# Four shared pairs of buffers for the rounded and low parts of U and V, and the first two U tiles taken beside the query projection

### What is the reference?

```
q = h @ wq                      # 384 x 1024 @ 1024 x 2048: the "query units", 16 of 128 columns
s = q . subkeys                 # scores; per head, the 16 best of 128 keys on each side
g = softmax(16 best sums)       # picked experts and their gates
act = gelu(h . U[idx])          # U: 16384 x 1024
y = sum over picks of g * act * V[idx]   # V: 16384 x 1024
```

### What was edited?

UHI, ULO, WHI and WLO become one set, BHI and BLO, of four pairs of buffers, for U tiles and V tiles alike. The rounding of U tile t now waits for TensorE to finish tile t-4, where it was t-2; the same for V tiles. Loops go by four tiles. UT, EHI, ELO, the raw buffers and the order of the loads stay as they are. The first two U tiles are transposed right behind the low part of the last query unit, rounded ahead of the last evacuation (and so ahead of the scores), and their low parts follow on GpSimd. The first V tile is no longer rounded there, but at the end of the U tiles together with the second. In the V loop VectorE now takes the low part of V tile t+1 ahead of ELO of tile t+1.

```diff
@@ -377,6 +377,18 @@
                 step(i, 0)
                 step(i, 1)
+        def s_quads(eng, first, count, step):
+
+            assert first % 4 == 0
+            if count >= 4:
+                with eng.Fori(first // 4, (first + count) // 4) as i:
+                    for j in range(4):
+                        step(2 * i + j // 2, j % 2, j)
+            for t in range((first + count) // 4 * 4, first + count):
+                step(t // 2, t % 2, t % 4)
+
+        BHI, BLO = [*UHI, *WHI], [*ULO, *WLO]
+
         NORM_BANK = (2, 0, 2, 0, 2)
...
@@ -672,10 +684,10 @@
                 pool.tensor_tensor(zg, out[:, 0:T], zg, ALU.subtract).then_inc(s_pm, 1)
                 pool.wait_ge(s_pm, g + 1)
             pool.sem_inc(s_ulo, 2)
-            with pool.Fori(0, LAYERS * P // 2) as i:
-                for k in range(2):
-                    pool.wait_ge(s_uhi, 2 * i + k + 1)
-                    pool.tensor_tensor(ULO[k][:, :], UT[:, k, :], UHI[k][:, :].bitcast(F32), ALU.subtract).then_inc(s_ulo, 1)
+            with pool.Fori(0, LAYERS * P // 4) as i:
+                for j in range(4):
+                    pool.wait_ge(s_uhi, 4 * i + j + 1)
+                    pool.tensor_tensor(BLO[j][:, :], UT[:, j % 2, :], BHI[j][:, :].bitcast(F32), ALU.subtract).then_inc(s_ulo, 1)
         @block.scalar
...
@@ -865,7 +880,19 @@
                     act.wait_ge(s_nkv, 32)
                 hi(f"wq{l}", 0, 1)
                 norm(2 * l + 1)
-                his(f"wq{l}", to_view(QT, f"wq{l}", 0), fresh=True)
+
+                def u_hi(i, k, j):
+                    g = P * l + 2 * i + k
+                    act.wait_ge(s_tr, g + 1)
+                    if l or isinstance(i, int) and i > 0 or not isinstance(i, int):
+                        act.wait_ge(s_S, g - 1)
+                    nc.scalar.activation(BHI[j][:, :], UT[:, k, :], ACT.Copy).then_inc(s_uhi, 1)
+
+                def first_u():
+                    u_hi(0, 0, 0)
+                    u_hi(0, 1, 1)
+
+                his(f"wq{l}", to_view(QT, f"wq{l}", 0), fresh=True, behind=first_u)
                 def copy_scores(tile):
                     g = TT * l + tile
...
@@ -875,19 +902,13 @@
                     nc.scalar.activation(SC[:, :, :].rearrange("p (a b) c -> p a (b c)", a=4), PS[:, 3:7, :], ACT.Copy)\
                         .then_inc(s_scc, 1)
-                def u_hi(i, k):
-                    g = P * l + 2 * i + k
-                    act.wait_ge(s_tr, g + 1)
-                    act.wait_ge(s_S, g + 1)
-                    nc.scalar.activation(UHI[k][:, :], UT[:, k, :], ACT.Copy).then_inc(s_uhi, 1)
-
                 def gelu(i, k):
                     act.wait_ge(s_S, P * l + 2 * i + k + 3)
                     act.wait_ge(s_sst[k], 16 * (P // 2 * l + i + 1))
                     nc.scalar.activation(GEL[:, k, :], PS[:, k, 0:T], ACT.Gelu).then_inc(s_gel, 1)
-                def s_step(i, k):
-                    u_hi(i + 1, k)
+                def s_step(i, k, j):
+                    u_hi(i + 1, k, (j + 2) % 4)
                     gelu(i, k)
                 def gates(half, turn, group):
...
@@ -902,12 +923,10 @@
                 gelu_table()
                 copy_scores(0)
-                u_hi(0, 0)
-                u_hi(0, 1)
                 at = 0
                 def s_steps_beside(first, count):
                     for t in range(first, first + count):
-                        s_step(t // 2, t % 2)
+                        s_step(t // 2, t % 2, t % 4)
                         for row, part in turns_beside(l, t):
                             if part == 3:
                                 next_mod_row(row)
...
@@ -939,15 +958,16 @@
                 for half in range(HALVES):
                     if half == 1:
                         picks_out(TT - 1)
-                    with act.Fori(0, TURNS) as i:
-                        for k in range(2):
-                            s_step(at // 2 + i, k)
+                    with act.Fori(0, TURNS // 2) as i:
+                        for j in range(4):
+                            k = j % 2
+                            s_step(at // 2 + 2 * i + j // 2, k, j)
                             if half >= 2 and k == 0:
                                 act.wait_ge(s_gst[half % 2], 16 * PIECES * ((HALVES - half % 2) // 2 * l + half // 2))
-                            gates(half, i, 2 * k)
-                            gates(half, i, 2 * k + 1)
+                            gates(half, 2 * i + j // 2, 2 * k)
+                            gates(half, 2 * i + j // 2, 2 * k + 1)
                     at += 2 * TURNS
-                s_tiles(act, at, S_REST - 2, s_step)
+                s_quads(act, at, S_REST - 2, s_step)
                 def w_hi(i, k):
...
@@ -957,16 +977,31 @@
                     nc.scalar.activation(EHI[k][:, :], SIN_[:, k, :], ACT.Copy).then_inc(s_whi, 1)
                 v = f"v{l}"
+
+                def v_hi(i, k, j, first=False):
+
+                    act.wait_ge(raw_in[k], filled(v, i))
+                    if first:
+                        act.wait_ge(s_S, P * (l + 1) + 2 * i + k - 1)
+                    else:
+                        act.wait_ge(s_unit, UNIT0[v] + 2 * i + k - 1)
+                    nc.scalar.activation(BHI[j][:, :], RAW[:, k, :], ACT.Copy).then_inc(s_hi, 1)
+
+                def v_step(i, k, j, first=False):
+
+                    w_hi(i, k)
+                    v_hi(i + k, 1 - k, (j + 1) % 4, first)
+
+                v_hi(0, 0, 0, first=True)
+                v_hi(0, 1, 1, first=True)
                 w_hi(0, 0)
                 gelu(P // 2 - 1, 0)
                 gelu(P // 2 - 1, 1)
-                with act.Fori(0, P // 2 - 1) as i:
-                    w_hi(i, 1)
-                    hi(v, i, 1)
-                    w_hi(i + 1, 0)
-                    hi(v, i + 1, 0)
+                v_step(0, 1, 1, first=True)
+                v_step(1, 0, 2, first=True)
+                v_step(1, 1, 3)
+                s_quads(act, 4, P - 5, v_step)
                 w_hi(P // 2 - 1, 1)
-                hi(v, P // 2 - 1, 1)
                 if l == 0:
                     hi("c_in", 0, 0)
                 for tile in range(TT):
...
@@ -1232,16 +1267,16 @@
                         ins = nc.tensor.transpose(PS[:, 7, q * P:q * P + P], src, IDENT[:, :])
                     ins.then_inc(s_ptr, 1)
-                def s_tile(i, k):
+                def s_tile(i, k, j):
                     g = P * l + 2 * i + k
                     pe.wait_ge(s_ulo, g + 3)
                     pe.wait_ge(s_gel, g + 1)
                     for c_ in range(KC):
                         cols = slice(c_ * P, c_ * P + P)
-                        nc.tensor.matmul(PS[:, k, 0:T], UHI[k][:, cols], HH[:, c_, :], start=c_ == 0, stop=False)
-                        nc.tensor.matmul(PS[:, k, 0:T], UHI[k][:, cols], HL[:, c_, :], start=False, stop=False)
-                        ins = nc.tensor.matmul(PS[:, k, 0:T], ULO[k][:, cols], HH[:, c_, :], start=False, stop=c_ == KC - 1)
+                        nc.tensor.matmul(PS[:, k, 0:T], BHI[j][:, cols], HH[:, c_, :], start=c_ == 0, stop=False)
+                        nc.tensor.matmul(PS[:, k, 0:T], BHI[j][:, cols], HL[:, c_, :], start=False, stop=False)
+                        ins = nc.tensor.matmul(PS[:, k, 0:T], BLO[j][:, cols], HH[:, c_, :], start=False, stop=c_ == KC - 1)
                     ins.then_inc(s_S, 1)
                 def gates(half, turn, k):
...
@@ -1256,17 +1291,17 @@
                                                    OH1[k][:, tok, :], start=True, stop=True)
                         ins.then_inc(s_gm, 1)
-                def v_tile(i, k, first=False, last=False):
+                def v_tile(i, k, j, first=False, last=False):
                     t = 2 * i + k
                     pe.wait_ge(s_wlo, P * l + t + 1)
                     pe.wait_ge(s_lo, UNIT0[f"v{l}"] + t + 3)
                     for tile in range(TT):
                         tok = slice(tile * P, tile * P + P)
-                        for q, (e, w) in enumerate(((EHI, WHI), (EHI, WLO), (ELO, WHI))):
+                        for q, (e, w) in enumerate(((EHI, BHI), (EHI, BLO), (ELO, BHI))):
                             for half in range(2):
                                 ins = nc.tensor.matmul(PS[:, 2 + 2 * tile + half, :], e[k][:, tok],
-                                                       w[k][:, 512 * half:512 * half + 512],
+                                                       w[j][:, 512 * half:512 * half + 512],
                                                        start=first and q == 0, stop=last and q == 2)
                         if last and tile + 1 < TT:
                             ins.then_inc(s_vtile, 1)
...
@@ -1297,20 +1332,18 @@
                 for half in range(HALVES):
                     if half == 1:
                         turn_picks(TT - 1)
-                    with pe.Fori(0, TURNS) as i:
-                        for k in range(2):
```

(85 more changed lines are left out.)

### Where does the old version spend its time?

The page is one execution under the profiler, slowest core; times in us unless marked ns, Lnnn a source line. Parts: engine busy times, 40 slices in busy tenths (PEclk is TensorE's granted clock), DMA queues, the critical chain, the costliest instruction groups (busy, mean ns, idle before and its releaser), DMA issues.

```text
span 3082.1 us, 51618 instructions
## 1 busy us (share of the span) xinstructions
PE 2916.7 (95%) x15772; PEld 2616.0 (85%) x15772; DVE 2020.7 (66%) x3636; ACT 1213.7 (39%) x1639; POOL 660.5 (21%) x293
## 2 busy tenths in 40 slices
PE   4778899999999999999998989999999989999998
PEld 2646889999999978888888889999999988888886
DVE  2333478888889755555556546999989855555555
ACT  2223333333555533333333343343455533333333
POOL 0210044545443400000000003555444330000000
PEclk8859999999999999999999999999999999999999
DMA  6523377776577777777763335555467777777774
GB/s 204 149 78 89 102 213 207 219 218 184 155 204 209 223 217 225 225 224 226 224 211 91 107 95 149 168 162 176 140 190 208 205 219 220 226 224 225 226 223 138
DMA packets 508675, 569.94 MB, mean 185 GB/s; under 512 B 46584, under 2 KB 456468, under 8 KB 508564
## 3 DMA queue, kind: packets, MB, share of 16 engines
q1 hardware_dynamic: 508276, 568.43, 62.2%
q10 hardware_dynamic: 288, 0.13, 0.0%
HBM read 466.05 MB, written 102.37 MB: 184 GB/s over the span
## 4 chain that ended last, share of the span: by engine, by line
issue 65%; PE 19%; POOL 12%; DMA 1%; SPq 1%; POOLq 0%; DVE 0%; ACT 0%; ACTq 0%
PE PS L1268 17%; POOL ULO L678 11%; DMA MODR<-in_mod_w_dram 1%; POOL AR L665 0%; PE PS L1063 0%; POOLq L675 0%; PE PS L1002 0%; DMA RAW<-in_a_out_w_dram 0%; SPq L448 0%; PE PS L1018 0%; DMA RAW<-in_peer_v_dram 0%; PE PS L1093 0%; POOL AR L670 0%; PE PS L1094 0%; PE PS L1095 0%
## 5 line engine op out<-in xcount | busy, mean ns | idle before, releaser
L678 POOL TENSOR_TENSOR ULO<-UT,UHI 128x1024 fp32r<-128x1024 f32 x256 | 630.4, 2463 | 1727.0 <-ACT UHI L882 1727.0
L1242 PE MATMUL PS<-HH,UHI 128*128 128x384 f32 x2048 | 702.5, 343 | 23.8 <-POOL ULO L678 23.8
L1585 DVE STREAM_TRANSPOSE UT<-URAW 128x1024 f32<-128x1024 f32 x256 | 566.9, 2215 | 186.4 <-POOL ULO L678 73.4
L1244 PE MATMUL PS<-HH,ULO 128*128 128x384 f32 x2048 | 688.4, 336 | 0.0
L1243 PE MATMUL PS<-HL,UHI 128*128 128x384 f32 x2048 | 687.7, 336 | 0.0
L882 ACT ACTIVATE UHI<-UT 128x1024 fp32r<-128x1024 f32 x256 | 271.0, 1060 | 731.5 <-PE PS L1244 697.3
L1420 DVE TENSOR_TENSOR WLO<-RAW,WHI 128x1024 fp32r<-128x1024 f32 x322 | 394.3, 1225 | 245.5 <-ACT WHI L767 244.5
L1268 PE MATMUL PS<-WHI,EHI 128*128 128x512 f32 x1536 | 473.7, 390 | 5.1 <-DVE WLO L1420 5.1
L1268 PE MATMUL PS<-WHI,ELO 128*128 128x512 f32 x1536 | 473.5, 389 | 0.0
L1268 PE MATMUL PS<-WLO,EHI 128*128 128x512 f32 x1536 | 473.4, 389 | 0.0
L1242 PEld LDWEIGHTS PS<-HH,UHI 128*128 128x128 f32 x2048 | 387.8, 189 | 38.4 <-issue 20.1
(11 more groups left out here) (185 smaller groups left out, 2844.3 us busy)
## 6 DMA issues: line engine op xcount, KB each, us to landing
URAW<-in_peer_u_dram SPq DMA_DIRECT2D x1024, 128.0 KB, 3.1
RAW<-in_peer_v_dram SPq DMA_DIRECT2D x256, 512.0 KB, 4.2
gelu_dram<-GEL SPq DMA_DIRECT2D x256, 192.0 KB, 2.0
AR<-gates_dram SPq DMA_DIRECT2D x128, 384.0 KB, 3.6
SIN_<-gelu_dram SPq DMA_DIRECT2D x256, 192.0 KB, 3.2
gates_dram<-AR SPq DMA_DIRECT2D x80, 512.0 KB, 3.5
MODR<-in_mod_w_dram SPq DMA_DIRECT2D x24, 1024.0 KB, 5.6
MODR<-in_mod_w_dram SPq DMA_DIRECT2D x96, 256.0 KB, 3.4
```

The costliest lines, as they stand in the source:

```text
L678: pool.tensor_tensor(ULO[k][:, :], UT[:, k, :], UHI[k][:, :].bitcast(F32), ALU.subtract).then_inc(s_ulo, 1)
L1242: nc.tensor.matmul(PS[:, k, 0:T], UHI[k][:, cols], HH[:, c_, :], start=c_ == 0, stop=False)
L1244: ins = nc.tensor.matmul(PS[:, k, 0:T], ULO[k][:, cols], HH[:, c_, :], start=False, stop=c_ == KC - 1)
L1585: V.transpose(UT[:, k, :].rearrange("p (c b e) -> p c b e", c=KC, b=4), URAW[:, k, :, :].rearrange("p b (j c) -> p c b j", c=KC)).then_inc ...
```

### How fast was the old version?

| | |
|---|---|
| time before, median of 3 | 3074.09 us |
| span of the profiled execution | 3082.1 us |
| busy: PE / PEld | 2916.7 us (95%) / 2616.0 us (85%) |
| busy: DVE / ACT / POOL | 2020.7 us (66%) / 1213.7 us (39%) / 660.5 us (21%) |
| PE waits for POOL's ULO, all U tiles | 23.8 us in 10 waits |
| PE waits for DVE's WLO in the V stages (L1268) | 5.1 us in 2 waits |
| transfer of one V tile (512 KB), issue to landing | 4.2 us, median |
| mean granted TensorE clock | 0.969 |

### What was expected?

It took TensorE to bound the kernel where the change acts, so only its idle time could come back: 13 us at the U tile starts plus 8 us from other waits, 3074 - 21 = 3053 us, range 3045 to 3067.

### Faster or slower?

New time over old: 1.0386, so slower.

| | before | after |
|---|---|---|
| time, median | 3074.74 us (3073.1 to 3081.41, 4 runs) | 3225.41 us (3191.14 to 3253.15, 4 runs) |
| ratio | | 1.0386, 95% interval 1.0364 to 1.0407 |
| span of the profiled execution | 3082.1 us | 3197.0 us |

The kernel became slower, by 3.9%. In 9 of 19 executions the kernels with four shared pairs took another 53 to 73 us, which none of 16 with two pairs did and no run here explains, so the ratios leave these out (3198.81 and 3191.14 us remain of the four above), and only the V stages are read from a profile of such an execution.

The account below looks back on a forecast made before the run.

Parts of the forecast that it names:

- The gain in the U tiles: U stages, both layers: less TensorE idling for ULO, 13 us at the tile starts plus 8 us elsewhere, 21 us.
- the starts of the U tiles: First U tile after the scores, each layer: TensorE goes straight into tile 0, saving 6.5 us per layer, 13 us for both.
- 5.3 us of idle time: Start of the U tiles: TensorE's wait for the first ULO, begun only after the scores are copied, goes; 5.3 us per layer.
- 2.5 us of clock: First U tile: about 18 matmuls no longer run 0.32 us apart but 0.18 us, saving 2.5 us per layer.
- The charge of 1.3 us: Before the scores: ScalarE rounds tile 1 ahead of the last evacuation, delaying the scores by some 1.3 us per layer.
- The eight waits outside the starts: TensorE's other waits for ULO, among U tiles and at the U stages' end: about 8 of 13.2 us come back.
- The V tiles give nothing: V tiles: no gain; TensorE waited for WLO only 5.1 us, hanging on the third V tile's load, still issued late.
- The prediction's way to the other side: V loop: load, rounding, low part chain over two tiles, 0.2 us too long, loses 26 us, about 3080 us; slower 0.06.

### Why was the prediction wrong?

The main cause, outright: in the V loop the change moved ELO, the low part of the weighed gelu values, behind the rounding and the low part of the same V tile. The load queue waits for ELO before it issues the V load two tiles ahead. So the load, its rounding, its low part, ELO and the next issue became one closed loop of 9.3 us for two tiles, where TensorE needs 8.1 (in 200 us of the V stage of layer 0 it started 771 matmuls, and 884 before, 36 for two tiles). The two V stages grew from 525.4 and 529.0 us to 594.8 and 599.3 us. Letting that load go out ahead of the wait for ELO, with every engine's order as changed, brought them back to 527.4 and 525.3 us and the kernel to 3053.91 us, the time that was predicted; the new order alone, in the old kernel with two pairs of buffers, made 3214.82 us.

- **The gain in the U tiles was right in its sum.** The prediction said 21 us; the stages with U tiles gained 19.2 us in the changed kernel, and with the V load released early the kernel was 0.8% (0.63 to 0.97%) faster than before.
- **Its terms came out otherwise, and partly by luck.** Of the starts of the U tiles it expected 13 us: 5.3 us of idle time and 2.5 us of clock in each layer, less 1.3 us because rounding ahead of the last evacuation would delay the scores. From the first score matmul to the start of the fourth U tile it took 25.72 us before and 19.12 after in layer 0, and 23.18 and 16.16 in layer 1, 13.6 us in all. That this meets the 13 is luck in part: errors cancelled. The charge of 1.3 us did not come: ScalarE was done with the two roundings and still waited 0.25 us for TensorE before it evacuated. Scores to first U matmul fell from 9.14 to 3.6 us in each layer. The clock came back too: the granted clock was 0.50 (the lower level, 1.2 GHz) from 401 to 407 us before, behind the 5.33 us of waiting, and 1.00 from 389 to 395 us after. Against these, the third U tile of layer 0 now waits 1.5 us for its low part. The eight waits outside the starts, 13.2 us before, are eight of 9.9 us now: they gave about 3 us and not 8.
- **"The V tiles give nothing": this is the step that failed.** It looked at what TensorE waited for before, 5.1 us, and put the new order on ScalarE and VectorE at nothing in its sum; measured were 139.7 us lost. What counts is the loop that the order closes through a load. In the old order ELO needed no V load of its own tile, only that of the tile before; in the new one it stands behind the load of its own tile.
- **The prediction's way to the other side was the right mechanism, with the wrong size and far too small a chance.** It named a chain of load, rounding and low part over two tiles, supposed that it might be 0.2 us too long, 26 us in all, and gave slower 6 in 100. It did not sum the chain, and it left ELO and the issues in the load queue out of it. With the median landing before the change, 4.2 us, and the other steps as measured after it (1.09 from rounding to low part, 1.14 to ELO, 0.82 to the issue of the gates, 1.22 from there over that of the gelu values to that of the V load), the loop is 8.5 us, already 0.3 over TensorE's 8.1. That alone would be an estimated 128 x 0.3 = 38 us.
- **The rest of the size fits pairing.** Measured were 139.7 us, 1.1 us for two tiles. Once the loop holds TensorE up, both buffers are released close together: the V loads are issued 1.5 us apart and then not for about 8 us, where they were 4.1 us apart. They land in 5.1 us (median) against 4.2, and the landing is part of the loop. With VectorE's order alone put back the loads spread again, landed in 4.3 us (median), and the kernel took 3061.42 to 3065.05 us, although ScalarE's half of the loop was still there. That pairing lengthens the landing fits all six traces (4.0 to 4.3 us where loads are spread, 5.0 to 5.1 us where they are paired); it was not tried by itself.
- **The four pairs of buffers are not at fault for the V stages.** With them and the old V order the V stages took 525.8 and 524.9 us. Two more pairs could not give this loop more room either: it closes over the two raw buffers, which the change left as they were.

The Trainium skill, Perfetto Trace Analysis, section Optimization Strategy, says that the same gap repeated on the engine that should be saturated can mean too few buffers for the next tile. The trace has such a gap, 122 waits for ELO, but it came with twice as many buffers for the V tile's parts, and with two pairs as well as with four; an order of release made it.

### What carries over to other kernels?

Before an operation is moved ahead of another on an in-order engine, ask which of the two releases a load, and whether the other one waits for a load. If so, walk once around: landing, every operation, the wait in the queue, and compare with what the busiest engine needs for as many tiles as there are buffers in that ring; more buffers further down do not count. Release a load by the operation that empties its own buffer, and issue it ahead of waits that it does not need: here one moved line was worth about 140 us.

### What did the hardware show that was not expected?

The same 512 KB load took longer when the DMA did less: 4.2 us at a mean of 225 GB/s before, 5.1 us at 197 GB/s after. The mean rate and the mean share (0.74 and 0.60) hide how uneven the traffic became. The windows of one turn of the loop after the change (stretch, its length, busy us and instructions of PE, PEld, DVE, ACT and POOL, granted clock, DMA share, GB/s):

```profile
1302.50:1308.50 6.00, 6.00 (x28) 4.99 (x27) 1.16 (x3) 0.52 (x1) 0.00 (x0) 1.00 0.84 293
1308.50:1311.50 3.00, 1.71 (x8) 1.09 (x8) 2.43 (x4) 2.16 (x4) 0.00 (x0) 1.00 0.03 11
```

While the pair of loads was under way the DMA moved 293 GB/s, and for the next 3 us 11 GB/s. So a loop slightly longer than the busiest engine's pace can cost more than its excess. With ELO put back ahead of the low part, the stretch from the rounding to the next V load's issue was only 0.4 us shorter (4.27 and 3.83 us, one turn each), but the median landing fell by 0.8 us with it, and the loss of 1.1 us for two tiles was gone.

The Trainium skill, DMA: Bandwidth & Descriptors, section Anatomy of one DMA — SWDGE (gpsimd) path, fits one transfer as about 2.0 us plus its bytes over 436 GB/s, on another issuing path. That would be an estimated 3.2 us for 512 KB; here, with other loads in flight, medians of 4.0 to 5.1 us were measured, and the measurement decides.
